# Moving 30 of the own stage's 44 products into the mix stage of a hybrid SSD and gated-delta decoder step

**Profile.** How to read it: one execution, slowest core, us unless ns; L and a number is a source line. 1 busy time by engine, 2 the same in 40 slices (tenths; PEclk the granted TensorE clock), 3 DMA queues, 4 the chain that set the end, 5 groups by cost and what they waited for, 6 DMA issues and landing times. The chain is left out here.

```text
span 1155.6 us, 22743 instructions; the slowest of 8 cores (1147.8 to 1155.6 us)
## 1 busy us (share of the span) xinstructions
PE 1058.3 (92%) x8533; PEld 996.6 (86%) x8533; DVE 722.5 (63%) x1581; ACT 468.1 (41%) x1054; POOL 352.6 (31%) x414
## 2 busy tenths in 40 slices
PE   4579999999999998789789999999789898999997
PEld 2479999999999998788668888888668688999997
DVE  4887788757888885453057777777397854134421
ACT  4545554525455453564244434443335431022210
POOL 1154554625454551530042221122051530001100
PEclk9799999999999999999889999999898989999999
DMA  7013334342434238999643321240320037999970
GB/s 196 10 37 96 99 102 120 103 110 74 120 101 122 74 93 234 297 309 288 178 119 83 83 62 45 61 95 2 68 73 20 2 128 225 318 335 328 316 252 19
DMA packets 93556, 156.01 MB, mean 135 GB/s; under 512 B 18066, under 2 KB 57618, under 8 KB 92810
## 3 DMA queue, kind: packets, MB, share of 16 engines
q1 hardware_dynamic: 93450, 154.58, 45.2%
HBM read 130.06 MB, written 24.50 MB: 134 GB/s over the span
## 5 line engine op out<-in xcount | busy, mean ns | idle before, releaser
L494 PE MATMUL c_ps<-h_hi,pwh 128*128 128x262 f32 x1008 | 289.4, 287 | 20.0 <-DVE pwl L705 10.1
L494 PE MATMUL c_ps<-h_lo,pwh 128*128 128x262 f32 x1008 | 288.2, 286 | 0.0
L494 PE MATMUL c_ps<-h_hi,pwl 128*128 128x262 f32 x1008 | 288.1, 286 | 0.0
L494 PEld LDWEIGHTS c_ps<-h_hi,pwh 128*128 128x128 f32 x1008 | 192.8, 191 | 21.4 <-DVE pwl L705 10.5
L494 PEld LDWEIGHTS c_ps<-h_lo,pwh 128*128 128x128 f32 x1008 | 193.1, 192 | 0.0
L494 PEld LDWEIGHTS c_ps<-h_hi,pwl 128*128 128x128 f32 x1008 | 192.8, 191 | 0.0
L740 DVE SCALAR_TENSOR_TENSOR p_flat<-p_flat,p_cw 128x1047 f32<-128x1047 f32 x108 | 144.7, 1341 | 0.1
L1748 POOL TENSOR_TENSOR f_mats<-f_AT,c_levels 128x512 f32<-128x512 f32 x49 | 60.3, 1263 | 150.2 <-DVE f_AT L1692 150.2
L705 DVE TENSOR_TENSOR pwl<-pw,pwh 128x512 fp32r<-128x512 f32 x72 | 79.2, 1099 | 25.8 <-ACT pwh L567 25.2
L1724 DVE TENSOR_TENSOR f_D<-f_D,c_ps 128x128 f32<-128x128 f32 (+1 forms) x336 | 69.5, 269 | 38.5 <-PE c_ps L1575 38.0
L161 PE MATMUL c_ps<-c_own_rows,o_w 128*128 128x138 f32 x544 | 66.3, 281 | 3.0 <-ACT o_U L1114 3.0
(11 more groups left out here) (473 smaller groups left out, 2234.2 us busy)
## 6 DMA issues: line engine op xcount, KB each, us to landing
projected<-c_O SPq DMA_DIRECT2D x36, 522.0 KB, 5.5
pw<-in_w_in SPq DMA_DIRECT2D x72, 256.0 KB, 4.6
o_w<-in_w_own SPq DMA_DIRECT2D x34, 512.0 KB, 10.7
c_xb<-projected SPq DMA_DIRECT2D x17, 256.0 KB, 4.7
c_first_w<-in_w_own SPq DMA_DIRECT2D x8, 512.0 KB, 9.4
f_kv<-projected SPq DMA_DIRECT2D x4, 1024.0 KB, 7.8
t_w<-in_w_up SPq DMA_DIRECT2D x8, 512.0 KB, 13.9
o_kl<-projected SPq DMA_DIRECT2D x2, 1792.0 KB, 13.3
```

The source lines that it names most:

```text
L494: ins = pe.matmul(out, l[s % RING][:, k, :], r[b][:, j, k, :], start=(begins and k == 0 and a == 0), stop=(k == HK - 1 and a == 2), skip_g ...
```

**Timings so far.**

- measured, two runs: 1158.36 and 1172.93 us, median 1165.65
- profiled execution: 1157.63 us; span 1155.6 us on the slowest core
- busy share of the span: PE 92%, PEld 86%, DVE 63%, ACT 41%, POOL 31%
- loads of the K rows (o_kl), 2 of 1792 KB: 13.3 us from issue to landing (median)
- loads of weights in the own stage (o_w), 34 of 512 KB: 10.7 us
- stores of projected tiles, 36 of 522 KB: 5.5 us

**Reference program.**

```python
h = rmsnorm(x, norm_w)
z, xbc, dt_raw, qkv, a_raw, b_raw, gate, mg_ssm, mg_gdn = split_cols(h @ w_in, IN_SIZES)
xbc, _ = causal_dwconv(xbc, s_ssm_conv, ssm_conv_w)      # 4 taps
xs, Bm, Cm = split_cols(silu(xbc + ssm_conv_b), ...)
qkv, _ = causal_dwconv(qkv, s_gdn_conv, gdn_conv_w)
q, k, v = split_cols(silu(qkv), ...)
q, k = l2norm(q) * GDN_DK ** -0.5, l2norm(k)
dt, g, beta = softplus(dt_raw + ...), -exp(gdn_a_log) * softplus(a_raw + ...), sigmoid(b_raw)
# chunked SSD scan over (xs, Bm, Cm, dt) and gated delta scan over (q, k, v, g, beta)
y_ssm = rmsnorm(y_ssm * silu(z)) @ w_ssm_out
y_gdn = (rmsnorm(y_gdn) * silu(gate)) @ w_gdn_out
x = x + (sigmoid(mg_ssm) * y_ssm + sigmoid(mg_gdn) * y_gdn) @ w_o
# then a convolved feed-forward block and a last rmsnorm
```

**Modification.** Products 18 to 47 of the list (18 that go through a SiLU, 12 merge gates) are computed in the mix stage: three in each of the pairs 1 to 10, after the second, fourth and sixth of the pair's seven steps. Their weight blocks pass through the two places of early_w, the three results of a pair lie in one of the two gps banks, one ScalarE instruction activates them into one of two buffers, and SyncE stores those to HBM. The own stage loads the 18 kept rows back. It has 14 products left (four now run ahead of it instead of three, four instead of five merge gates are early), its side steps are placed closer together, the K rows are loaded earlier, the masks are cast on VectorE instead of ScalarE, and the first eight products use eight banks.

```diff
-EARLY = 5
+EARLY = 4
+BATCH, BATCHES = 3, 10
+SILU_IN, MERGE_IN = 18, 12
+NKEPT = NOT - SILU_IN
...
-HEAD = 3
+HEAD = 4
...
+            def load_inner(n):
+                if n >= 2:
+                    sp.wait_ge(inner_product, n - 1)
+                sp.dma_start(early_w[:, n % 2], d["w_own"][NKEPT + n]).then_inc(inner_in.sems[n % 2], 16)
+
+            def store_inner(b):
+                sp.wait_ge(inner_kept, b + 1)
+                at = BATCH * b
+                out = rows_out[:, at:at + BATCH, :] if at < SILU_IN else gates_out[:, at - SILU_IN:at - SILU_IN + BATCH, :]
+                sp.dma_start(out, inner_rows[b % 2]).then_inc(inner_out.sems[b % 2], 16)
+
+            load_inner(0)
+            load_inner(1)
             for p in range(PAIRS):
...
                 if p < LASTP:
                     reload_first(p)
                     reload_rest(p)
+                if 1 <= p <= BATCHES:
+                    load_inner(BATCH * (p - 1) + 2)
...
                 if p:
                     store(1, p - 1)
+                    if 2 <= p <= BATCHES + 1:
+                        store_inner(p - 2)
                     store(0, p - 1)
+                if 1 <= p < BATCHES:
+                    load_inner(BATCH * p)
+                    load_inner(BATCH * p + 1)
...
+            def inner(n):
+                b, i = divmod(n, BATCH)
...
+                if i == 0 and b >= 2:
+                    pe.wait_ge(inner_kept, b - 1)
...
+                pe.wait_ge(inner_in.sems[n % 2], inner_in.at(n // 2))
+                full_product(pe, gps[:, b % 2, i * NTAIL:(i + 1) * NTAIL], early_w[:, n % 2], own_rows[:, :, NPROJ - NTAIL:NPROJ], True, True).then_inc(
+                    inner_product, 1)
...
                 for j in range(7):
                     for b in range(2):
                         unit(p, j, b)
+                    if 1 <= p <= BATCHES and j % 2:
+                        inner(BATCH * (p - 1) + j // 2)
...
+            def keep_inner(b):
+                act.wait_ge(inner_product, BATCH * (b + 1))
...
+                act.activation(inner_rows[b % 2].rearrange("p u n -> p (u n)"), gps[:, b % 2, 0:BATCH * NTAIL],
+                               ACT.Silu if BATCH * b < SILU_IN else ACT.Sigmoid).then_inc(inner_kept, 1)
...
-    NU, RAW, BANKS, FIRST, GATES = NOT + NMG - EARLY, 9, 4, 2, 4
+    NU, STEPS, RAW, BANKS, FIRST = NKEPT, 24, 9, 4, 2
...
-        RAW_AT, SOFT_AT, SUMS_AT, DECAY_AT, PARTS_AT, LEAN_AT = 12, 15, 19, 21, 24, 41
-        K_AT, SQUARE_AT, HIGH_AT, SIZE_AT, ROWS_AT = (12, 24), (16, 29), (18, 22, 30, 34), (21, 25, 33, 37), 39
-        TURN_AT = (27, 30, 33)
+        RAW_AT, SOFT_AT, SUMS_AT, DECAY_AT, CAST_AT, PARTS_AT, LEAN_AT = 7, 9, 11, 13, 14, 15, 23
+        SQUARE_AT, HIGH_AT, SIZE_AT, ROWS_AT = (9, 16), (10, 12, 17, 19), (12, 14, 19, 21), 22
+        TURN_AT = (17, 19, 21)
+        K_DONE = (KT0 + KT) // 2 - 1
...
+            def load_k(hb):
+                if hb:
+                    sp.wait_ge(k_lo_done, 2)
+                else:
+                    for i in range(2):
+                        sp.wait_ge(stored.sems[i], stored.at(K_DONE))
...
+            sp.dma_start(own[:, NU:NOT, DEAD:NOWN], rows_kept).then_inc(rows_kept_in, 16)
```

More of the change, by code:

```diff
@@ L73 @@
 NMG = 16
-EARLY = 5
+EARLY = 4
+BATCH, BATCHES = 3, 10
+SILU_IN, MERGE_IN = 18, 12
+NKEPT = NOT - SILU_IN
+assert SILU_IN + MERGE_IN == BATCH * BATCHES and MERGE_IN + EARLY == NMG and SILU_IN % BATCH == 0
 LP = NLEAN * C
@@ L205, with mix_phase @@
     "conv_new", "own_conv_new", "prompt_ssm", "prompt_gdn", "running_ssm", "running_gdn", "ffn_new", "y"))}
-HEAD = 3
-def mix_phase(nc, d, ones, scratch, by_channel, own_rows, early_gates, early_w, O, banks, stored, own_product, outputs_written):
+HEAD = 4
+def mix_phase(nc, d, ones, scratch, rows_out, gates_out, by_channel, own_rows, early_gates, early_w, O, banks, stored, own_product, outputs_written):
     UW, UP = 3 + TP + 7 * NB, TP + 7 * NB
@@ L231, in mix_phase @@
         cw, cb, gw = sb("p_cw", [P, CT, W4]), sb("p_cb", [P, CT]), sb("p_gw", [P, KD, 48])
-        early_weights = (early_w[:, 0], early_w[:, 1], w[:, 0], w[:, 1], temp[:, :, :, :].rearrange("p a k n -> p (a k) n"))
+        early_weights = (early_w[:, 0], early_w[:, 1], w[:, 0], w[:, 1])
         assert len(early_weights) == EARLY
@@ L246, in mix_phase @@
         assert kept_at + 4 * WB <= KD * T
-        head_w = [cut(side, 0, KD, P)] + [U[:, (LASTP - 1) % 2, u, 0:KD * P].rearrange("p (k n) -> p k n", n=P) for u in range(2)]
+        head_w = ([cut(side, 0, KD, P)] + [U[:, (LASTP - 1) % 2, u, 0:KD * P].rearrange("p (k n) -> p k n", n=P) for u in range(2)]
+                  + [temp[:, :, :, :].rearrange("p a k n -> p (a k) n")])
         assert len(head_w) == HEAD
+        inner_rows = [cut(side, i * BATCH * NTAIL, BATCH, NTAIL) for i in range(2)]
         squares = (cut(O_flat, 0, HK, WB), cut(side, 0, HK, WB))
@@ L271, in mix_phase @@
         own_kept, gate_product_done, gathered_done = Event(nc, "p_own_kept"), Event(nc, "p_gate_product"), Event(nc, "p_gathered")
-        early_in = [nc.alloc_semaphore(f"p_early_in{n}") for n in range(3)]
+        early_in = [nc.alloc_semaphore(f"p_early_in{n}") for n in range(2)]
+        inner_in, inner_out = Loads(nc, "p_inner_in", 2), Loads(nc, "p_inner_out", 2)
+        inner_product, inner_kept = nc.alloc_semaphore("p_inner_product"), nc.alloc_semaphore("p_inner_kept")
         next_in = nc.alloc_semaphore("p_next_in")
@@ L405, in store @@
                 sp.dma_start(scratch[2 * p + u], O[:, u, :]).then_inc(stored.sems[u], 16)
+            def load_inner(n):
[9 more added lines that the diff above has]
+            load_inner(1)
             for p in range(PAIRS):
-                if p == GATE:
+                if p == BATCHES + 1:
                     first = NOT + NMG - EARLY
+                    sp.wait_ge(inner_product, BATCH * BATCHES)
                     sp.dma_start(early_w[:, :, :, :], d["w_own"][first:first + 2].rearrange("u p k n -> p u k n")).then_inc(early_in[0], 16)
@@ L417, in _ @@
                     sp.dma_start(w[:, :, :, :], d["w_own"][first + 2:first + 4].rearrange("u p k n -> p u k n")).then_inc(early_in[1], 16)
-                    sp.dma_start(early_weights[4], d["w_own"][first + 4]).then_inc(early_in[2], 16)
+                    sp.dma_start(head_w[3], d["w_own"][3]).then_inc(head_in[3], 16)
                 if p:
                     store(1, p - 1)
+                    if 2 <= p <= BATCHES + 1:
+                        store_inner(p - 2)
                     store(0, p - 1)
+                if 1 <= p < BATCHES:
+                    load_inner(BATCH * p)
+                    load_inner(BATCH * p + 1)
+            for i in range(2):
+                sp.wait_ge(inner_out.sems[i], 16 * (BATCHES // 2))
             sp.dma_start(head_w[0], d["w_own"][0]).then_inc(head_in[0], 16)
@@ L497, in unit @@
                 ins.then_inc(product[b].sem, 1)
+            def inner(n):
+                b, i = divmod(n, BATCH)
+                if n == 0:
+                    pe.wait_ge(own_kept.sem, own_kept.at(0))
+                    pe.wait_ge(ln_done.sem, ln_done.at(3))
+                if i == 0 and b >= 2:
+                    pe.wait_ge(inner_kept, b - 1)
+                if i == 0 and b == GATE - 1:
+                    pe.wait_ge(gathered_done.sem, gathered_done.at(3))
+                pe.wait_ge(inner_in.sems[n % 2], inner_in.at(n // 2))
+                full_product(pe, gps[:, b % 2, i * NTAIL:(i + 1) * NTAIL], early_w[:, n % 2], own_rows[:, :, NPROJ - NTAIL:NPROJ], True, True).then_inc(
+                    inner_product, 1)
             pe.wait_ge(made.sem, made.at(0, 1))
@@ L504, in _ @@
                     pe.wait_ge(w_lo.sem, w_lo.at(gate_slot))
+                    pe.wait_ge(inner_kept, min(GATE - 1, BATCHES))
                     for n, (b, half) in enumerate(((0, 0), (0, 1), (1, 0), (1, 1))):
@@ L511, in _ @@
                         unit(p, j, b)
-            pe.wait_ge(gathered_done.sem, gathered_done.at(3))
-            pe.wait_ge(own_kept.sem, own_kept.at(0))
+                    if 1 <= p <= BATCHES and j % 2:
+                        inner(BATCH * (p - 1) + j // 2)
+            pe.wait_ge(inner_kept, BATCHES)
             for n in range(EARLY):
@@ L620, in regular @@
                         finish(0, p - 1)
+                if j == 6 and 1 <= p <= BATCHES:
+                    keep_inner(p - 1)
+            def keep_inner(b):
+                act.wait_ge(inner_product, BATCH * (b + 1))
+                if b == 0:
+                    for half in range(2):
+                        act.wait_ge(joined[half].sem, joined[half].at(0, 4))
+                if b >= 2:
+                    act.wait_ge(inner_out.sems[b % 2], inner_out.at(b // 2 - 1))
+                act.activation(inner_rows[b % 2].rearrange("p u n -> p (u n)"), gps[:, b % 2, 0:BATCH * NTAIL],
+                               ACT.Silu if BATCH * b < SILU_IN else ACT.Sigmoid).then_inc(inner_kept, 1)
```

(100 more changed lines are left out.)

**Estimate beforehand.** TensorE was taken to bound the mix stage and a side-work chain the shortened own stage. 54 + 3 - 39 = +18 us gave 1184 from the median or 1176 from the profiled execution; forecast 1180 us, range 1161 to 1198.

**After the run.** Run time went up by 2.3%.

The changed kernel took 1190.61 us (median of 11 runs, 1187.69 to 1193.51) against 1163.61 us before (median of 10, 1157.19 to 1172.95), measured side by side: ratio 1.023, 95% interval 1.019 to 1.027, so 27.0 us slower. The profiled execution of after took 1192.45 us, with a span of 1190.6 us on its slowest core (core 3) and 1173.3 us on its quickest; before, the cores lay between 1147.8 and 1155.6 us. The ten runs of before lie in two groups, five from 1157.19 to 1159.57 us, to which its trace belongs, and five from 1167.66 to 1172.95, and on the chip of the experiments it took 1172.84 and 1171.79 us at a lower granted clock on some cores (there, medians of the runs in which no die was slowed), so the experiments are compared by the lengths of the stages in their traces as well as by their times.

A forecast was written before the change was run, and what follows sets the result against it.

The forecast's parts named there:

- within 2%: Whole kernel: the case that the time changes by no more than 2% either way; chance 0.65.
- A product put between two tiles is paid in full.: Mix stage: TensorE is full there, so thirty products at about 1.8 us each lengthen it by 54 us.
- Late weight blocks cost 3 us.: Mix stage: weight blocks come two at a time behind the stores; 3 us allowed for late ones.
- Without the products the side work sets the own stage's length, about 79 us.: Own stage: a chain of side work, not the products, sets its length, about 79 us instead of 117.8.
- The rival, an own stage paced by its DMA stream at 61 us: Own stage: DMA stream sets its length, 61 us; gives back 57, kernel time 1165 us; no separate chance given.
- A chain of two K loads, two squares and four rounds, 54 us, and 25 us for the rest.: Own stage: loads 27, squares 6, rounds 21 us; start, convolved tiles, row scales, store and stage change estimated at 25.
- It gives back 39.: Own stage: shrinking from 117.8 to about 79 us gives back 39 us.
- The sum of +18 us: Whole kernel: 54 us of products plus 3 of late blocks minus 39 given back by the own stage.

**Why the prediction was right in direction and in the own stage's length, and short by 11 us.**

The cause of the slowdown is this. The 30 products went into a stage that TensorE already filled, and left a stage of 114 us in which they had covered a chain of side steps of about 79. With the own stage's part of the change alone and no products in the mix stage, the kernel took 1126.94 us; with them 1190.61. They lengthen the mix stage by 64.4 us (397.4 to 461.8, mean of the eight cores) and shorten the own stage by only 35.0 (114.4 to 79.4). To break even, the own stage would have had to fall to 114.4 - 64.4 = 50.0 us.

Point by point, against a prediction of 1180 us in the range 1161 to 1198, with "within 2%" as the likeliest case. The measured time lies in the range, but it is 2.3% slower (1.9 to 2.7).

- "A product put between two tiles is paid in full." It held. With weight blocks that were always there, the mix stage was 56.5 us longer; 30 products at the 1.8 us read from the trace of before gave 54. The term was 2.5 us too small.
- "Late weight blocks cost 3 us." This was the term most wrongly sized: 7.9 us on average, 2.5 to 13.7 by core. By the program's order, with two places a third block can only be asked for when the first product of its place is done, and its load then stands behind the stores in SyncE's queue; how much each of the two costs was not measured apart. On the slowest core TensorE's matmuls and weight loads sat idle 7.3 us, in six places, waiting for such blocks, and the cores now spread over 1173.3 to 1190.6 us, of which the slowest counts.
- "Without the products the side work sets the own stage's length, about 79 us." The length held: 79.4. That the products do not set it was shown by cutting each of the 14 that are left to one step and loading none of their weights: 76.6 us. The rival, an own stage paced by its DMA stream at 61 us, fell with the same run: with the DMA share down from 0.58 to 0.38 the stage lost only 2.8 us.
- "A chain of two K loads, two squares and four rounds, 54 us, and 25 us for the rest." The total came out by luck: errors in its parts cancel. The step that failed is the second K load as a link. On all eight cores it landed 6.8 to 9.5 us after its issue, and its square began only 15.6 to 17.6 us after it, because ScalarE, in its program's order, first waited for VectorE's six suffix sums and then took the results of the last three products. With that load and its square left out, 13.3 + 3.2 us of the sum, the stage lost 2.9 us, about the square alone. In the load's place stood what was not foreseen: GpSimd's selects stretch VectorE's steps, the six suffix sums from 1.32 to 7.76 or 12.21 us by core, and on three cores a remainder from 2.03 to between 5.65 and 6.55. With two of the three selects left out and the third put behind the sums the stage lost only 1.1 us, since the last products, whose weight blocks stood behind the second K load in SyncE's queue, then held ScalarE instead. With the load, its square and those selects out of the way together it lost 9.4 us. The summing of a round on TensorE, put at 1.5 us, took 3.2 in the last two rounds. In all 70.0 us remain without the second load, where the prediction's terms would leave 79 - 16.5 = 62.5: the steps that are left are 7.5 us longer than they were put. A full split of the 70.0 us by step was not measured.
- "It gives back 39." It gave back 35.0. The prediction took the 117.8 us of the slowest core of before; the mean of the eight cores was 114.4. The length after was right, the length before was not that of a typical core.

The sum of +18 us thus becomes +29.4 by 4.9 us of late blocks, 2.5 of products and 4 of the give-back; 27.0 us were measured.

**What to carry to other kernels.**

Before work is moved from one stage to another, ask of the receiving stage whether the same engine fills it, and of the giving stage how long it would be without that work: the difference of the two answers, not the work that was moved, is the gain. An engine that is 84% busy in a stage can still hide a serial chain of side steps 70% as long as the stage (79 of 114 us here), and that chain shows only when the engine's work goes away; first shorten the chain, then move the work. Where a load has two places and its issue waits in a queue behind stores, charge its lateness on the slowest core. Compare stage lengths as means over the cores or core by core, not one core's value with a mean. And where leaving out one step brings little, read from the trace at which wait the engine stood then, before the step is called unimportant: two removals that gave 2.9 and 1.1 us alone gave 9.4 together.

**What the runs showed of the hardware.**

GpSimd's selects (120x5120 bf16, 4.74 to 6.60 us each) hold back VectorE's instructions that run beside them, though not every one. The remainder of 128x1792 took 2.02 us alone and 6.55 beside them, and six additions of 128x32 took 7.76 us on core 3 and 12.21 on core 0 of the changed kernel, against 1.32 where the selects were out of the way; beside the selects the quickest of these additions took 0.19 us and the slowest 4.63. Where one select was left, behind the suffix sums, it was the cast of a 128x512 mask that took 4.97 us instead of 0.42. Before the change it was the masking of 128x432, 5.03 us, that lay there; it takes 0.61 now. The Trainium skill, page "SBUF — State Buffer", section "Who interferes with whom", says that VectorE and GpSimd share a pair of SBUF ports which is an exclusive lock. These rows agree with it: the same instruction is slow beside a select and quick without one.

A wait at the head of SyncE's queue holds back loads behind it that do not depend on it: 30.5 us before the second K load, in the last 18 us of which the DMA engines were 15% busy while three weight blocks stood behind it.

The own stage was granted less clock as TensorE's work in it shrank: 0.95 with TensorE busy 84% of the stage before the change, 0.75 with 58% after it, 0.61 with 33% where its products were cut to one step. The summing of the squares of k, eight matmuls of 448 columns a round, shows the price: 1.9 us in the first round of the changed kernel's core 3 (561 to 563 us, granted clock 1.00), 3.2 us in each of the last two (from 595.7 and 602.7 us, granted clock 0.50, the lower of its two levels). The last two rounds are on the chain that ends the stage, so about 2.6 us of it go to the clock there, an estimate from these two lengths.
